# Merge and experts in one phase, the layer norm folded into the scores, and weights loaded during the delta rule

### What does this kernel compute?

```python
def _layer_norm(x, g, b):
    mu = jnp.mean(xf, axis=-1, keepdims=True)
    var = jnp.mean(jnp.square(xf - mu), axis=-1, keepdims=True)
    y = (xf - mu) * lax.rsqrt(var + LN_EPS)
    return (y * g + b)
...
    merged = jax.nn.sigmoid(gate_pool) * y_a + jax.nn.sigmoid(gate_delta) * y_b   # y_a, y_b: products with w_br_pool, w_br_delta
    mix = jnp.einsum('bld,de->ble', merged, w_out)
...
    h = _layer_norm(ALPHA * h + mix, ln1_g[i], ln1_b[i])
...
    q = jnp.einsum('td,dq->tq', xt, wq)                   # 16 query blocks of 128
    s1 = jnp.einsum('thc,hnc->thn', q[..., :half], sub_k1)
    s2 = jnp.einsum('thc,hnc->thn', q[..., half:], sub_k2)
    v1, i1 = lax.top_k(s1, 16)
    v2, i2 = lax.top_k(s2, 16)
    cand = v1[..., :, None] + v2[..., None, :]            # top 16 of these: score, idx = ia * 128 + ib
...
        hid = jnp.einsum('thkd,td->thk', u_tab[idx], xx)
        act = jax.nn.gelu(hid, approximate=False) * softmax(score)
        return jnp.einsum('thk,thkd->td', act, v_tab[idx])
...
    h = _layer_norm(ALPHA * h + peer, ln2_g[i], ln2_b[i])
```

### Which lines change?

The mix phase and the experts phase become one. The sum ALPHA * h + mix, called r here, is transposed before it is normalised, and its columns are scaled by the norm's gain on the way out of PSUM. The query products take two columns more, gain and bias, so that the mean and the deviation enter each score block as a product over two rows (two more matmuls per block) and a scale per token in the copy of the scores. The normalised rows are still made on VectorE, for the dot products. The weights of both branches, the first norm's vectors and `w_out` are loaded in pieces between the chunks of the delta rule; the second norm's vectors come as one row and are widened by four matmuls at slots 40 to 46. The ring stays at 12: four buffers overlie the late half of `w_out`, the gates and the first norm's vectors.

```diff
+            w_br = io["w_branches"].rearrange("p (b c) -> p b c", c=D)
+            w_out = io["w_out"].rearrange("p (b c) -> p b c", c=D)
+
+            def load_delta_weights(h):
+                sp.wait_ge(sig["vr_raw"], 2 * h + 2)
+                sp.dma_start(k["w_delta"][:, h], w_br[:, h]).then_inc(k["w_delta_in"], 16)
+
+            def load_over_keys(g):
+                sp.wait_ge(sig["read_raw"], 2 * (2 * g + 2))
...
+                if g < POOL_GROUPS:
+                    sp.dma_start(k["w_pool"][:, g], w_br[:, HEADS + g]).then_inc(k["w_pool_in"], 16)
+                else:
+                    sp.dma_start(k["w_out"][:, g - POOL_GROUPS], w_out[:, g - POOL_GROUPS]).then_inc(k["w_out_in"], 16)
+
             for c in range(RING, N_CHUNKS):
                 n = n_of(c)
                 sp.wait_ge(sig["m64"], n - RING)
                 sp.wait_ge(sig["z64"], n - RING)
                 load_inverse(sp, k, io, c)
-
-            sp.wait_ge(sig["kr_raw"], N_CHUNKS)
-            sp.wait_ge(sig["vr_raw"], N_CHUNKS)
-            w_br = io["w_branches"].rearrange("p (b c) -> p b c", c=D)
-            sp.dma_start(k["w_pool"], w_br[:, HEADS:]).then_inc(k["w_pool_in"], 16)
-            sp.dma_start(k["w_delta"], w_br[:, :HEADS]).then_inc(k["w_delta_in"], 16)
-            sp.wait_ge(sig["read_raw"], 2 * LAST)
-            sp.wait_ge(sig["qk_raw"], 1)
-            sp.dma_start(k["w_out"], io["w_out"].rearrange("p (b c) -> p b c", c=D)[:, :DB // 2]).then_inc(k["w_out_in"], 16)
+                if c == RING:
+                    for i in range(2):
+                        sp.dma_start(k["norm1"][:, i], row_bcast(io[("ln1_g", "ln1_b")[i]])).then_inc(k["norm1_in"], 16)
+                elif c % 2:
+                    load_delta_weights((c - 5) // 2)
+                    if c >= 7:
+                        load_over_keys((c - 7) // 2)
+                elif c < 14:
+                    b = (c - 6) // 2
+                    sp.dma_start(k["w_out_late"][:, b], w_out[:, DB // 2 + b]).then_inc(k["w_out_late_in"], 16)
+            for g in range(5, HEADS):
+                if g > 5:
+                    load_delta_weights(g)
+                load_over_keys(g)
...
+        WD, WO = k["w_delta"], (k["w_out"], k["w_out_late"][:])
+        norm1, gates = k["norm1"][:], k["merge_gates"]
...
+        own_rows = [(WO[1][:, 2 * r:2 * r + 2].rearrange("p b c -> p (b c)"), 0) for r in range(2)]
+        own_rows += [(gates[:], 0), (norm1.rearrange("p i c -> p (i c)"), 0)]
...
+            sp.dma_start(columns[:], io["ln1_columns"].rearrange("p (b i) -> p b i", i=2)).then_inc(k["columns_in"], 16)
+            load_query(sp, k, io, 0)
+            sp.dma_start(KEYS[:], io["keys"].rearrange("c (n e) -> c n e", e=N_KEYS)).then_inc(keys_in, 16)
+            for i in range(1, 6):
+                load_query(sp, k, io, i)
+            sp.wait_ge(sig["yb"], NH)
+            for i in range(6, 8):
+                load_query(sp, k, io, i)
+            sp.wait_ge(sig["q_raw"], 2)
+            for i, n in enumerate(("ln2_g", "ln2_b")):
+                sp.dma_start(norm2_row[:, i * D:(i + 1) * D], io[n].rearrange("(a k) -> a k", a=1)).then_inc(k["norm2_in"], 16)
...
+            pool.wait_ge(k["columns_in"], 16)
+            nc.gpsimd.tensor_copy(hx[:, :, OWN:], columns[:]).then_inc(sig["columns"], 1)
...
+            def raw_scores(n):
                 pe.wait_ge(sig["q"], n + 1)
                 if n >= 2:
+                    pe.wait_ge(sig["sums"], n - 1)
+                mm(TP[0:2, n % 2, 0:N_KEYS], QT[n % 2][:, OWN:], KEYS[:, n, :], start=True, stop=True)
+                if n >= 2:
                     pe.wait_ge(sig["s"], n - 1)
...
+                mm(SP_[n % 2][:, 0:N_KEYS], QT[n % 2][:, 0:OWN], KEYS[:, n, :], start=True, stop=False).then_inc(sig["s_mm"], 1)
+
+            def shift_scores(n):
+                pe.wait_ge(sig["sums"], n + 1)
+                mm(SP_[n % 2][:, 0:N_KEYS], token_rows[:], GB[n % 2][:], start=False, stop=True).then_inc(sig["s_raw"], 1)
...
+            pe.wait_ge(sig["mT"], 2)
+            pe.wait_ge(k["w_out_late_in"], 16 * (DB // 2))
+            out(0, 1).then_inc(sig["mix"], 1)
+            out(1, 1, range(2))
+            pe.wait_ge(sig["r"], 1)
+            turn(0, k["h1"]).then_inc(sig["r_turned"], 1)
+            out(1, 1, range(2, 4)).then_inc(sig["mix"], 1)
+            pe.wait_ge(sig["columns"], 1)
+            pe.wait_ge(sig["scaled0"], 1)
+            query(0, range(4))
+            pe.wait_ge(sig["r"], 2)
+            turn(1, k["h1"]).then_inc(sig["r_turned"], 1)
+            query(1, range(4))
+            pe.wait_ge(sig["scaled1"], 1)
+            query(0, range(4, DB)).then_inc(sig["q_raw"], 1)
+            pe.wait_ge(sig["std1"], 1)
+            nc.tensor.transpose(TP[0:2, 0, 0:OWN], token[:], k["ident"][:]).then_inc(sig["token_raw"], 1)
+            query(1, range(4, DB)).then_inc(sig["q_raw"], 1)
+            pe.wait_ge(keys_in, 16)
+            pe.wait_ge(sig["token"], 1)
+            raw_scores(0)
+            raw_scores(1)
+            shift_scores(0)
+            shift_scores(1)
+            query(2).then_inc(sig["q_raw"], 1)
             for n in range(3, NQ):
...
+                query(n).then_inc(sig["q_raw"], 1)
+                raw_scores(n - 1)
+                if n > 3:
+                    shift_scores(n - 2)
+            raw_scores(NQ - 1)
+            shift_scores(NQ - 2)
+            shift_scores(NQ - 1)
...
+            def widen(i):
+                if i == 0:
+                    pe.wait_ge(k["norm2_in"], 32)
+                if i >= 2:
+                    pe.wait_ge(sig["norm2"], i - 1)
+                mm(TP[:, i % 2, :], k["ones"][0:1, :], norm2_row[:, i * 512:(i + 1) * 512], start=True, stop=True).then_inc(sig["norm2_raw"], 1)
...
+            def take_sums(n):
+                act.wait_ge(sig["s_mm"], n + 1)
+                if n >= 2:
                     act.wait_ge(sig["s_raw"], n - 1)
...
+                nc.scalar.copy(GB[n % 2][:], TP[0:2, n % 2, 0:N_KEYS]).then_inc(sig["sums"], 1)
 
             def take_scores(n):
                 act.wait_ge(sig["s_raw"], n + 1)
-                nc.scalar.copy(SC[:, n, :], SP_[n % 2][:, 0:N_KEYS]).then_inc(sig["s"], 1)
-
+                nc.scalar.activation(SC[:, n, :], SP_[n % 2][:, 0:N_KEYS], ACT.Copy, scale=rstd1[:]).then_inc(sig["s"], 1)
...
+            for b in range(DB // 2):
+                last = nc.scalar.activation(hx[:, b, 0:OWN], TP[:, 0, b * P:(b + 1) * P], ACT.Copy, scale=columns[:, b, 0:1])
+            last.then_inc(sig["scaled0"], 1)
+            act.wait_ge(sig["var1"], 1)
+            nc.scalar.activation(token[:, 1:2], token[:, 1:2], ACT.Sqrt).then_inc(sig["std1"], 1)
...
+                    shifted(1).then_inc(sig["h1"], 1)
...
+            h = lambda i: half(k["h1"], i)
+            scaled = lambda i: stt(out=h(i), in0=h(i), scalar=mv1[:, 0:1], in1=norm1[:, 0, i * 512:(i + 1) * 512], op0=ALU.subtract, op1=ALU.mult)
+            shifted = lambda i: stt(out=h(i), in0=h(i), scalar=rstd1[:], in1=norm1[:, 1, i * 512:(i + 1) * 512], op0=ALU.mult, op1=ALU.add)
...
+                stt(out=h(c), in0=h(c), scalar=ALPHA, in1=MX[:, c, :], op0=ALU.mult, op1=ALU.add).then_inc(sig["r"], 1)
+                dve.wait_ge(sig["r"], c + 1)
+                ch.mark(nc.vector.bn_stats(stats1[:, c, :], h(c)))
+            dve.wait_ge(k["columns_in"], 16)
+            dve.wait_ge(sig["r_turned"], NH)
+            tt(hx[:, DB // 2:, 0:OWN], TP[:, 1].rearrange("p (b t) -> p b t", t=OWN), columns[:, DB // 2:, 0:1].to_broadcast([P, DB // 2, OWN]),
+               ALU.mult).then_inc(sig["scaled1"], 1)
+            ch.wait()
+            ch.step(nc.vector.bn_aggr(mv1[:], stats1[:]))
+            ch.mark(ts(token[:, 0:1], mv1[:, 0:1], -1.0, None, ALU.mult))
+            ts(token[:, 1:2], mv1[:, 1:2], LN_EPS, None, ALU.add).then_inc(sig["var1"], 1)
+            dve.wait_ge(k["norm1_in"], 32)
+            ch.step(scaled(0))
+            dve.wait_ge(sig["std1"], 1)
+            nc.vector.reciprocal(rstd1[:], token[:, 1:2]).then_inc(sig["rstd1"], 1)
+            dve.wait_ge(sig["rstd1"], 1)
+            shifted(0).then_inc(sig["h1"], 1)
+            ch.step(scaled(1))
...
+            k["w_out_late"] = late(own_scope, "w_out_late", [P, DB // 2, D])
+            k["norm1"] = late(own_scope, "norm1", [P, 2, D])
...
-            mix_phase(nc, k, io)
-            own_scope.close()
-            experts_phase(nc, k, io)
+            mix_experts_phase(nc, k, io)
...
```

More of the change, by code:

```diff
@@ L1485, in turned @@
                     for e in range(2):
-                        nc.vector.transpose(x[rows(e), :, e, :], p64(z)[rows(e)]).then_inc(sig[done], 1)
+                        nc.vector.transpose(x[rows(e), :, e, :], z[rows(e)].rearrange("p (m t) -> p m t", t=CHUNK)).then_inc(sig[done], 1)
                 def join(raw, done, out):
                     on(raw)
-                    tt(out[:], ZT[q][:], bx[:, 0:W2], ALU.add).then_inc(sig[done], 1)
```

(110 more changed lines are left out.)

57 lines of the change are left out of this document (27 added, 30 removed).

### What did one profiled run look like?

One profiled execution on the slowest core, in us unless ns is written; L12 is line 12 of the kernel. 1 busy time (PEld: TensorE's weight loads), 2 busy tenths in 40 slices (PEclk: granted clock), 3 DMA queues, 4 the chain that ended last, 5 costly groups with the idle time before them and its releaser, 6 DMA issues. The chain is left out here.

```text
span 933.1 us, 13516 instructions; the slowest of 8 cores (925.2 to 933.1 us)
## 1 busy us (share of the span) xinstructions
PE 781.2 (84%) x5096; PEld 557.0 (60%) x5096; DVE 583.9 (63%) x1270; ACT 276.8 (30%) x572; POOL 316.4 (34%) x313
## 2 busy tenths in 40 slices
PE   6999999999979979999997988775666767677876
PEld 4889999899968768888644953222222222232332
DVE  7636776779856767877522866565647474744345
ACT  5543445522246723322200241211102121210112
POOL 6612333310000077787200425342332423433430
PEclk9999999999999999999998998788888888878778
DMA  8114224232386711110979799999999999999995
GB/s 242 38 28 121 56 63 76 58 72 91 50 267 241 254 46 45 43 38 28 354 192 345 264 332 334 339 330 341 334 339 324 345 333 339 330 339 340 333 338 202
DMA packets 64487, 200.20 MB, mean 215 GB/s; under 512 B 31223, under 2 KB 37895, under 8 KB 46120
## 3 DMA queue, kind: packets, MB, share of 16 engines
q0 software_dynamic: 18736, 134.23, 42.5%
q1 hardware_dynamic: 36856, 62.90, 22.1%
q10 hardware_dynamic: 8832, 2.23, 1.3%
HBM read 193.79 MB, written 5.55 MB: 214 GB/s over the span
## 5 line engine op out<-in xcount | busy, mean ns | idle before, releaser
L1814 PE MATMUL peer_acc<-kT,peer_diag 128*128 128x512 f32 x168 | 95.2, 719 | 35.1 <-ACT peer_diag L1868 35.0
L1814 PE MATMUL peer_acc<-peer_rows,peer_diag 128*128 128x512 f32 x176 | 94.8, 701 | 34.4 <-ACT peer_diag L1868 34.4
L1814 PE MATMUL peer_acc<-vT,peer_diag 128*128 128x512 f32 x168 | 90.7, 690 | 33.9 <-ACT peer_diag L1868 33.9
L1814 PEld LDWEIGHTS peer_acc<-peer_rows,peer_diag 128*128 128x128 f32 x176 | 38.8, 226 | 90.1 <-issue 48.0
L1814 PEld LDWEIGHTS peer_acc<-kT,peer_diag 128*128 128x128 f32 x168 | 38.1, 234 | 89.8 <-issue 45.4
L1863 ACT ACTIVATE peer_gelu<-peer_hid 128x4 f32<-128x4 f32 (+2 forms) x36 | 7.4, 205 | 279.4 <-DVE vT L1946 97.9
L1814 PEld LDWEIGHTS peer_acc<-vT,peer_diag 128*128 128x128 f32 x168 | 36.3, 222 | 87.0 <-issue 44.5
L1946 DVE SCALAR_TENSOR_TENSOR peer_rows<-peer_rows,h_own 128x1024 f32<-128x1024 f32 x44 | 53.1, 1224 | 50.2 <-DMA peer_rows<-in_peer_uv,peer_idx 50.1
L1946 DVE SCALAR_TENSOR_TENSOR vT<-vT,h_own 128x1024 f32<-128x1024 f32 x42 | 51.1, 1224 | 52.3 <-DMA vT<-in_peer_uv,peer_idx 52.2
L1946 DVE SCALAR_TENSOR_TENSOR kT<-kT,h_own 128x1024 f32<-128x1024 f32 x42 | 51.1, 1225 | 49.2 <-DMA kT<-in_peer_uv,peer_idx 49.2
L1769 POOL DMA_INDIRECT peer_rows<-in_peer_uv,peer_idx x42 | 47.1, 1121 | 85.2 <-PE peer_acc L1814 77.0
(11 more groups left out here) (409 smaller groups left out, 1486.9 us busy)
## 6 DMA issues: line engine op xcount, KB each, us to landing
own_wg<-in_w_gates SPq DMA_DIRECT2D x12, 1024.0 KB, 7.0
w_kv<-in_w_kv SPq DMA_DIRECT2D x15, 512.0 KB, 4.3
kT<-in_x SPq DMA_DIRECT2D x8, 512.0 KB, 10.0
vT<-in_w_branches SPq DMA_DIRECT2D x1, 4096.0 KB, 22.2
w_query<-in_w_query SPq DMA_DIRECT2D x4, 1024.0 KB, 23.9
w_own<-in_w_own SPq DMA_DIRECT2D x7, 512.0 KB, 6.5
a_skewed<-room ACTq DMA_DIRECT2D x8, 272.0 KB, 4.1
an<-a_skewed SPq DMA_DIRECT2D x17, 128.0 KB
```

Of the source, the lines that this page charges most:

```text
L1814: return nc.tensor.matmul(ACC[:, c, :], DIAG[s % DIAGS][:], ROWS[s % RING][:, D + c * 512:D + (c + 1) * 512], start=False, stop=s == SLOTS ...
```

### How long did it take before?

| | before |
|---|---|
| median of 3 runs | 928.83 us (928.59 to 930.16) |
| span of the profiled execution, slowest of 8 cores | 933.1 us (fastest core 925.2) |
| TensorE busy | 781.2 us, 84% |
| VectorE busy | 583.9 us, 63% |
| ScalarE busy | 276.8 us, 30% |
| GpSimd busy | 316.4 us, 34% |
| indirect gathers of expert rows | 134.23 MB of 200.20 MB moved |
| DMA in the chain of waits | 20% |
| TensorE in the chain of waits | 12% |

### What was expected?

DMA engines were taken to bound the kernel once the experts' rows are gathered. From 928.8 us, 6.2 us came off for earlier indices and 0.7 us was added for the ring: 923.3 us, range 919.3 to 927.3.

### What happened to the run time?

The kernel now needs 1.7% more time.

The changed kernel takes 945.7 us (945.35 to 946.14, 4 runs), the kernel before 929.5 us (928.59 to 930.3, 4 runs). The ratio is 1.0167, with a 95% interval of 1.0147 to 1.0188: it is slower by 16.2 us, where 923.3 us was forecast. The 928.83 us of the table before are the median of three of these four runs.

The account below looks back on a forecast made before the run.

Parts of the forecast that it names:

- The gathers are bound by DMA, so the time after the first indices is fixed by bytes.: Expert row gathers: DMA engines 0.99 busy at 336 GB/s, 3.1 us per gather; the change gains what it brings indices forward.
- The first full gather comes 6.2 us earlier than it would.: Merged phase: first scores near 507.5 us, 6.9 us earlier; first gather by full indices near 518.7 us, 6.2 us earlier.
- Two more products per block cost 0.44 us, 6.2 us over the loop.: Query loop: two added matmuls per block, each like a 0.22 us score product; 14 blocks, loop ends near 542 us as before.
- The ring is just kept fed, 0.7 us lost.: Expert row buffers: ten gathers last to 553 to 555 us, first buffer free near 551; 0.7 us taken off.
- Weight pieces meet idle DMA engines and cost nothing.: Delta rule: weights loaded there meet idle DMA engines and were not waited for before; no gain, no loss.
- The way to a slower time: Query loop and delta rule: ScalarE waits, 0.5 us per block, and held-up loads starve the ring 8 us; about 931 us, slower 0.09.

Follow-up runs that it names:

- the first six kernels of the table: The kernel before, the changed kernel, and the changed kernel with one edit each: inverse blocks in two loads, weight loads at the end, extra products in one shape, extra products left out.
- the last two: Changed kernel with weight loads behind the delta rule and extra products left out, 922.2 us; changed kernel with inverse blocks in two loads and extra products 128 by 128, 929.0 us.
- the four experiments before them: Changed kernel with one edit each: inverse blocks in two loads 935.7 us, weight loads at the end 937.1, extra products left out 931.0, extra products in one shape 935.6.

### Why was the prediction wrong?

The main cause of the measured outcome is the query loop of the merged phase. With two extra products per block it was 1.12 us longer per block (3.13 against 2.01) and freed the buffers for expert rows (a ring of 12) so late that the DMA engines stood idle for 14.1 us on the slowest core. It cost 14.7 us: without these products the kernel took 931.0 us and not 945.7. The second cause is the place of the weight loads, 8.6 us: with the loads issued behind the delta rule again, and not between its chunks, the kernel took 937.1 us. With both out it took 922.2 us against 929.9 of the kernel before, which is 7.7 us faster.

- **The gathers are bound by DMA, so the time after the first indices is fixed by bytes.** Half right. Where the queue is fed it is so: DMA share 0.99 to 1.00 from 600 us on. But it holds only while a buffer is free, and for that the forecast allowed only 0.7 us of loss.
- **The first full gather comes 6.2 us earlier than it would.** Right in mechanism and nearly in size: from the start of the merge it was 5.8 us earlier (48.0 against 53.8). First scores were forecast 6.9 us after the second half of the product with `w_out` reaches VectorE, and came 6.9 us after it.
- **Two more products per block cost 0.44 us, 6.2 us over the loop.** This step failed, and most of the miss hangs on it. A block grew by 1.12 us. The row it was priced from, 0.22 us for a score product, was one whose weight load was hidden under the product before it (it started 0.11 us ahead of its own product). With 2 weight columns or 2 rows load and product started together, so the loads were not hidden. With the same products all in the shape 128 by 128 a block took 2.46 us, and the kernel 935.6 us: 10.1 us of the loss were the shapes and 4.6 us the products.
- **The ring is just kept fed, 0.7 us lost.** This failed by the step before, and also by itself. The first freed buffer was expected near 551 us on a core whose merge began at 471 us, 80 us on; it came 92 us after the merge began. Over 14 blocks 0.68 us of unforeseen time each are 9.5 us; on top came one wait of TensorE for ScalarE, 1.7 us, and one block at the lower clock, some 1.6 us. The buffers that hold query weights first also came free later, every 6.26 us in place of 4.02. The forecast had 2 to 4 us of slack here (supply until 553 to 555, release at 551), so whatever went beyond it went into idle DMA. And the slack was read from a core of the die on which ScalarE did not come late in this loop. With blocks of 2.46 us, as forecast, the DMA engines were idle for 0.3 to 2.1 us on that kind of core, but for 4.3 to 7.5 us on the four cores where it did, and the slowest core sets the time. In the kernel before TensorE had such waits too, of 2.1 to 3.9 us on cores 0 to 3, and at most 1.0 us of DMA time was lost there.
- **Weight pieces meet idle DMA engines and cost nothing.** This step failed too, by 8.6 us. The engines were idle, the queue was not: a 128 KB inverse block ran on a few engines only, at 46 GB/s and 2.85 us, and four per pair of chunks took 11.4 of 14.2 us. Three pieces of 512 KB per pair did not fit behind them: a pair lasted 16.3 us, and TensorE waited 9.8 us for inverse blocks in the delta rule where it had waited 2.5. With these blocks issued as two loads of 64 rows, and all pieces in place, the delta rule was back from 149.7 to 140.7 us, and the kernel took 935.7 us. The Trainium skill ("DMA: Bandwidth & Descriptors", section "Rules for kernel authors") has the reason for the few engines: an outermost dimension smaller than 16 confines a copy to at most as many engines; it was 2 here, and the trace agrees with a DMA share of 0.15 while these blocks load. This low share was the sign of it, and the forecast read it as room.
- **The way to a slower time** that the forecast held against itself named both costs: waits on ScalarE in the loop, 0.5 us more per block, and pieces that hold up the delta rule's loads. Both came, the first by unhidden weight loads; of waits on ScalarE there was one on the slowest core, 1.7 us. The forecast let the two cost 8 us together; they cost 23.5 us.

By terms: 929.5 us, less 7.7 us for the merged phase without its extra products, plus 14.7 and 8.6 us, is 945.1 us, against 945.7 measured: within the noise the costs neither cover nor enlarge each other.

### What carries over to other kernels?

Read a low DMA share together with the rate and the length of the loads in flight: a queue can be full while most engines are idle, and whatever is put behind it delays its next load. When a product is added to a tight loop on TensorE, price it with its weight load unless the trace shows one of the same shape hidden, and keep shapes equal where zeros are cheap. When the time is bound by a ring of buffers, compare the moment when the last free buffer is filled with the moment when the first comes free; where the two meet, anything added ahead of the release is paid in full. Make the comparison on the core where this stretch is longest, which need not be the slowest core of the trace before.

### What did the runs show of the hardware?

- A weight load of 128 by 2 or 2 by 128 between those of 128 by 128 ended the overlap on both sides: 0.31, 0.42 and 0.41 us per score step against 0.22, and 0.2 us on the query product that follows. The Trainium skill ("TensorE: Matmul & The Clock Gate", section "Step-by-step: what each phase is for") says that a weight load is pulled ahead of products in flight when the row groups do not conflict or when it goes to the background weight buffer. The loads of equal shape agree, 0.11 us ahead; across the change of shape no load went ahead here.
- A 128 KB load with a slowest dimension of 2 moved at about 46 GB/s; as two loads of 64 rows it went through in bursts of up to 419 GB/s together with the weights.
- On the four cores of one die ScalarE came late once in the query loop, at the same point of its program (56.6 to 57.0 us after the merge began, in the kernel after). Its copy of the query block on cores 0 to 3 started 5.75 to 6.17 us after its instruction before, where 1.62 us was usual, and TensorE waited 1.36 to 1.78 us for it. What held ScalarE up stays open.
- TensorE's granted clock fell after that wait: 1.00 up to 535 us on the slowest core after, 0.50, the lower of the two levels, from 536 to 539 us, and the 16 matmuls of that block's query product took 3.45 us in place of 1.99. With the inverse blocks in two loads the cores of that die had the same wait, of 1.36 to 1.78 us, and no query product at the lower clock.
- In each profiled execution the stretch from the first full gather to the first diagonal was longer on the cores of one die than on the other die, by 1.4 to 6.7 us: on cores 0 to 3 in the first six kernels of the table, on cores 4 to 7 in the last two, which ran on another chip than the four experiments before them. What chooses the die stays open.
